# An encoder trunk on one core: a quarter of the opening's sums on another engine, and the gathering of tokens reordered

### Which function is being tuned?

```python
for l in range(2):
    mod = silu(c) @ w_ada[l] + b_ada[l]                 # 1024 -> 6 x 1024
    sh1, sc1, gt1, sh2, sc2, gt2 = split(mod, 6)
    h = rmsnorm(x, g_mix[l]) * (1 + sc1) + sh1
    x = x + gt1 * mixer(h)     # gated conv and latent attention; q and k are
                               # rms-normed per head, then rotated
    h = rmsnorm(x, g_ffn[l]) * (1 + sc2) + sh2
    x = x + gt2 * moe(h)       # top 2 of 16 experts of width 256, and a shared one
```

### Which lines change?

It has five parts.

1. Opening. Each chunk `ada` of layer 0 comes in two pieces as before, but the scale half has a signal of its own. Quarter 0 stays on TensorE. For quarters 1 to 3 VectorE multiplies the eight blocks of rows by silu(c) of their partition and adds them, in two chains (even and odd blocks), by halves of 256 columns: 18 instructions a quarter (`scale_first`). `first_columns` then multiplies the sums by a column of ones, which also sums over the partitions. The copies of ScalarE for these quarters go, and the slots are freed by VectorE's sums.
2. `angles` and the sine move behind the last quarter.
3. 18 filler turns come ahead of the wait for `c_ready` in the opening; the 12 in the attention entry go.
4. Attention entry: tile 0 is normed ahead of tile 1's sums.
5. Experts: blocks 10 and 11, the turns, blocks 12 to 15; group 2's blocks come behind `gate_up(2)`. ScalarE's and VectorE's order follows; VectorE's gating of `w_s_down` stays in step 1.

```diff
-    chunk(("ada", 0, i), [(C, 0, k * 2 * P, w_ada[...]) for k in range(2)],
-          ada_products_done(0, i + 1))
+    chunk(("ada", 0, i), [(C, 0, 0, shift), (C, 0, 2 * P, scale, first_scale_loaded[i])],
+          first_sums(0, 2 * i) if i else ada_products_done(0))
...
 # VectorE
+def scale_first(i):
+    w = slot(("ada", 0, i), C)
+    for k in range(2):
+        at = slice(k * 2 * P, (k + 1) * 2 * P)
+        acc = first_acc[:, i, at]
+        if k == 0:
+            ve.wait_ge(*loaded(("ada", 0, i)))
+        else:
+            ve.wait_ge(first_scale_loaded[i].sem, 16)
+        odd = first_odd[:, i, at]
+        for q in range(C):
+            a = odd if q % 2 else acc
+            if q < 2:
+                ins = nc.vector.tensor_scalar(a, w[:, q, at], c_act[:, q, 0:1], None, ALU.mult)
+            else:
+                ve.wait_ge(dve.sem, step[0] - 1)
+                ins = nc.vector.scalar_tensor_tensor(out=a, in0=w[:, q, at], scalar=c_act[:, q, 0:1],
+                                                     in1=a, op0=ALU.mult, op1=ALU.add)
+            step[0] += 1
+            ins.then_inc(dve.sem, 1)
+        ve.wait_ge(dve.sem, step[0])
+        nc.vector.tensor_tensor(acc, acc, odd, ALU.add).then_inc(first_sums.sem, 1)
+        ve.wait_ge(*first_sums(0, 2 * i - 1 + k))
 first_modulation(0)
 first_block(0)
-first_modulation(1)
-first_block(1)
-angles()
-for i in range(2, 4):
+for i in range(1, 4):
+    scale_first(i)
     first_modulation(i)
     first_block(i)
+angles()
...
+qk_mean_squares(0)
+norm_heads(0)
+qk_mean_squares(1)
 for t in range(T):
-    ve.wait_ge(*rstd_ready(l, 4 + t))
-    link(nc.vector.tensor_tensor(flat, flat, of_tile(rstd, t)..., ALU.mult))
+    if t:
+        link(norm_heads(t))
...
 if i == 1:
-    for n in range(C + 1, 2 * C, 2):
+    for n in range(C + 1, C + 4, 2):
         modulate_gathered(n, n % 4)
     for b in range(4):
         ...
+    for n in range(C + 5, 2 * C, 2):
+        modulate_gathered(n, n % 4)
...
+elif i == 2:
     for n in range(2 * C + 1, 3 * C, 2):
         modulate_gathered(n, n % 4)
...
 # TensorE
 turn(psum[:, 0, 0:C], c_rows).then_inc(c_psum.sem, 1)
+keep_busy(18, 7)
 pe.wait_ge(*c_ready(0))
...
 def first_columns(i):
-    pe.wait_ge(*first_row(0, i + 1))
+    pe.wait_ge(*(first_sums(0, 2 * i) if i else first_row(0)))
...
-    if i < 3:
-        first_products(i + 1)
     first_unit(i, 2)
...
-keep_busy(12, 7)
 pe.wait_ge(*qk_ready(l, T))
...
 if i < STEPS:
     gate_up(i)
+if i == 2:
+    gather_rest(2)
...
 if i == 1:
-    gather_rest(1, range(2, C))
+    gather_rest(1, range(2, 4))
     turn_weighted()
-    gather_rest(2)
+    gather_rest(1, range(4, C))
     pe.wait_ge(*weights_read(l, 4))
```

More of the change, by code:

```diff
@@ L219, in trunk @@
         ada_accs = (w_lat[:, 0:4 * BANK], part(3072, 4 * BANK))
+        first_acc = part(3072, 4, BANK)
+        first_odd = part(5128, 4, BANK)
         v_sb = part(9736, T, NH, VD)
@@ L308, in trunk @@
         pool = signal("pool_step_done")
-        ada_products_done = signal("ada_products_done", 4)
+        ada_products_done = signal("ada_products_done")
+        first_scale_loaded = [signal(f"first_scale{i}_loaded") for i in range(4)]
+        first_sums = signal("first_rows_scaled_and_summed", 6)
         ada_scaled = signal("ada_rows_scaled")
@@ L514, in trunk @@
             a = i * 2 * P
[L515 to L517 removed]
+            shift, scale = (w_ada[0, :, k * D + a:k * D + a + 2 * P].rearrange("(c p) n -> p c n", p=P) for k in range(2))
+            chunk(("ada", 0, i), [(C, 0, 0, shift), (C, 0, 2 * P, scale, first_scale_loaded[i])],
+                  first_sums(0, 2 * i) if i else ada_products_done(0))
             chunk(("first", i), [(2, 0, 0, w_in[0, a:a + 2 * P, o_cc:o_cc + FIRST_COLS]
@@ L566, in pieces_before @@
         def pieces_before(n):
-            return [q for i in range(n % RING, n + 1, RING) for q in chunks[i][0]]
+            return [q for i in range(n % RING, n + 1, RING) for q in chunks[i][0] if len(q) == 4]
         PRM = {}
@@ L631, in load @@
             def load(slot_at, pieces, signalled):
-                for rows, a, at, src in pieces:
+                for rows, a, at, src, *own in pieces:
                     if callable(src):
@@ L635, in load @@
                     dst = slot_at.rearrange("p (k n) -> p k n", k=rows)[:, a:a + src.shape[1], at:at + src.shape[2]]
-                    sp.dma_start(dst, src).then_inc(signalled.sem, 16)
+                    sp.dma_start(dst, src).then_inc((own[0] if own else signalled).sem, 16)
             experts = {}
@@ L1041, in _ @@
                             .then_inc(tanh_ready.sem, 1)
+                    if i == 2:
+                        for n in range(2 * C, 3 * C, 2):
+                            modulate_gathered(n, n % 4)
                     if i == 5:
@@ L1050, in _ @@
                         if i == 1:
-                            for n in range(C, 2 * C, 2):
+                            for n in range(C, C + 4, 2):
                                 modulate_gathered(n, n % 4)
                             read_turned()
-                            for n in range(2 * C, 3 * C, 2):
+                            for n in range(C + 4, 2 * C, 2):
                                 modulate_gathered(n, n % 4)
@@ L1316, in of_tile, with heads_of, qk_mean_squares @@
                     return v[:, t * 2 * NH:(t + 1) * 2 * NH]
-                for t in range(T):
+                def heads_of(t):
+                    return qk[:, t].rearrange("p a h d -> p (a h) d")
+                def qk_mean_squares(t):
                     ve.wait_ge(*qk_squares(l, t + 1))
```

42 lines of the change are left out of this document (20 added, 22 removed).

### What does the profiler show before the change?

How to read it: one execution, slowest core, us unless ns; L and a number is a source line. 1 busy time by engine, 2 the same in 40 slices (tenths; PEclk the granted TensorE clock), 3 DMA queues, 4 the chain that set the end, 5 groups by cost and what they waited for, 6 DMA issues and landing times.

```text
span 732.9 us, 9130 instructions
## 1 busy us (share of the span) xinstructions
PE 691.9 (94%) x3395; PEld 466.5 (64%) x3395; DVE 366.4 (50%) x735; ACT 155.4 (21%) x371; POOL 38.2 (5%) x35
## 2 busy tenths in 40 slices
PE   4999999999998998999789999999999999899986
PEld 2668788888746846434256878888875684643423
DVE  3203256757668755256262031867664375525625
ACT  2102242222002124111131112223220212411111
POOL 1000030011011000000000001200200000000000
PEclk9999999999999999999899999999999999999989
DMA  9999443687999778999999353367896918889993
GB/s 322 339 344 364 162 160 106 251 342 304 361 398 410 295 269 306 354 400 393 390 346 388 113 192 115 115 230 286 348 347 231 411 43 268 307 341 404 393 389 137
DMA packets 81622, 213.80 MB, mean 292 GB/s; under 512 B 7390, under 2 KB 16676, under 8 KB 76456
## 3 DMA queue, kind: packets, MB, share of 16 engines
q1 hardware_dynamic: 78448, 211.57, 76.9%
q10 hardware_dynamic: 3128, 1.63, 1.0%
HBM read 212.13 MB, written 1.05 MB: 291 GB/s over the span
## 4 chain that ended last, share of the span: by engine, by line
PE 76%; DMA 9%; DVE 7%; ACT 2%; SPq 2%; issue 2%; ACTq 1%; POOL 0%; DVEq 0%; POOLq 0%
PE psum L1832 23%; PE psum L2255 11%; PE psum L2104 7%; DMA ring<-in_w_e_up 6%; PE psum L1777 5%; PE psum L2284 4%; PE psum L2117 4%; PE psum L1908 4%; PE psum L2168 3%; PE psum L2299 3%; DMA ring<-in_w_o 2%; SPq L636 2%; PE psum L2209 2%; PE psum L2063 2%; PE psum L1956 2%
## 5 line engine op out<-in xcount | busy, mean ns | idle before, releaser
L1832 PE MATMUL psum<-hT,ring 128*128 128x256 f32 x768 | 169.9, 379 | 0.0
L1832 PEld LDWEIGHTS psum<-hT,ring 128*128 128x128 f32 x768 | 145.7, 190 | 20.5 <-issue 0.8
L2255 PE MATMUL psum<-ring,work 128*32 128x512 f32 (+2 forms) x448 | 89.2, 628 | 7.9 <-DMA ring<-in_w_e_up 7.8
L2255 PEld LDWEIGHTS psum<-ring,work 128*32 128x32 f32 (+2 forms) x448 | 28.9, 132 | 64.1 <-issue 53.0
L1832 PE MATMUL psum<-work,ring 128*128 128x256 f32 x256 | 56.2, 380 | 1.9 <-DVE work L1356 1.1
L2104 PE MATMUL psum<-ring,work 128*128 128x512 f32 (+1 forms) x160 | 56.2, 508 | 1.5 <-DMA ring<-in_w_o 1.5
L1777 PE MATMUL psum<-ident,work 128*128 128x128 f32 (+3 forms) x266 | 42.0, 289 | 14.3 <-DVE work L1170 6.5
L1832 PEld LDWEIGHTS psum<-work,ring 128*128 128x128 f32 x256 | 48.4, 190 | 10.0 <-DVE work L1356 2.0
L1777 PEld LDWEIGHTS psum<-ident,work 128*128 128x128 f32 (+3 forms) x266 | 31.2, 145 | 35.0 <-issue 23.3
L2284 PE MATMUL psum<-ring,work 128*32 128x512 f32 (+2 forms) x256 | 50.9, 596 | 0.0
L1372 DVE SCALAR_TENSOR_TENSOR work<-ring,c_act,work 128x2048 f32<-128x2048 f32 x21 | 49.6, 2362 | 2.2 <-DMA ring<-in_w_ada 2.0
(11 more groups left out here) (246 smaller groups left out, 778.9 us busy)
## 6 DMA issues: line engine op xcount, KB each, us to landing
ring<-in_w_ada SPq DMA_DIRECT2D x20, 2048.0 KB, 9.1
ring<-in_w_in SPq DMA_DIRECT2D x12, 2048.0 KB, 12.1
ring<-in_w_e_down SPq DMA_DIRECT2D x16, 1024.0 KB, 11.8
ring<-in_w_e_gate SPq DMA_DIRECT2D x64, 256.0 KB, 7.5
ring<-in_w_e_up SPq DMA_DIRECT2D x64, 256.0 KB, 7.9
ring<-in_w_e_down SPq DMA_DIRECT2D x32, 512.0 KB, 11.3
ring<-in_w_e_gate SPq DMA_DIRECT2D x24, 512.0 KB, 8.4
ring<-in_w_e_up SPq DMA_DIRECT2D x24, 512.0 KB, 10.1
```

Source lines behind the costliest of these rows:

```text
L1832: ins = nc.tensor.matmul(psum[:, b, m * S:(m + 1) * S], w[:, q, a + m * P:a + (m + 1) * P], src[:, q, :], start=q == 0, stop=q == k - 1)
L2255: ins = nc.tensor.matmul(psum[k * width:(k + 1) * width, 4 + i % 2, :] .rearrange("p (g n) -> p g n", g=2), gathered(q, i * P + k * width, ...
```

### How long did it take before?

| | us |
|---|---|
| median of 3 runs (lowest, highest) | 733.7 (733.16, 734.12) |
| the profiled execution's own time | 734.79 |
| its span | 732.9 |
| TensorE busy (3395 products) | 691.9, 94% |
| VectorE busy (735 instructions) | 366.4, 50% |
| ScalarE busy (371) | 155.4, 21% |
| GpSimd busy (35) | 38.2, 5% |
| read from memory | 212.13 MB, 291 GB/s over the span |

### What was predicted before the run?

TensorE was taken to bound the kernel, with three quarters of the chain of waits. Opening 5.6, attention 2.1 and experts 8.0 us sum to 15.7, giving 718.0 us against the median 733.7; range 711 to 725.

### Did it help?

New time over old: 0.9722, so faster.

The changed kernel takes 713.15 us (median of four runs, 712.28 to 714.2), the kernel before 733.62 (733.16 to 734.12) on the same chip: a ratio of 0.9722, 95% interval 0.9704 to 0.9739. That is 20.5 us, where 15.7 were forecast; 713.15 lies inside the range, 2.2 us above its low end. Two runs among the experiments, of 1193 and 4033 us, lie far outside all others and are left out of every median and ratio. The profiled execution took 712.4 (span 710.7), so from profile to profile the spans differ by 22.2 us, which the stages account for.

What follows compares the result with a forecast made beforehand.

Steps and rivals of the forecast that it cites:

- Opening, products: Opening: products of quarters 1 to 3 leave TensorE, 3 x 1.85 = 5.55 us, with VectorE's sums hidden under TensorE.
- Opening, 18 turns: Opening: filler turns before `c_ready` cost nothing and do not lift the clock; 0, bounds 0 and -5 us.
- Rival 1: Opening: the 18 turns or their sequel bring the high clock before 13.4 us; -5 more, 713 us; chance 0.15.
- Attention: Attention entry: norming tile 0 first gives -0.9 and -1.2 us in layers 0 and 1, with GpSimd's power at 4.28 us.
- Experts: Experts: TensorE's own path -0.8 us in both layers, earlier weights 3.0 and 5.0 us; sum -8.0, bounds -0.8 and -13.
- the cap: Experts' end: the stream of weights, by the last `w_e_down` piece's landing, limits the gain to 3.0 us in layer 0.
- the margin: Last `down`: layer 0's last piece lands at 374.2, just as wanted (372.49 + 1.8); in layer 1, 1 us to spare.
- The pause: Transfers before the fourth pass's weights stand still 2.8 and 4.4 us; issue 5.0 us earlier closes both.
- TensorE's own path: Experts: the new order's savings and waits (+0.9 for a copy, +0.3 at `shared_down`) sum to -0.4 us a layer.
- rival 2: Experts: the stream is no cap, as late landings come from transfers issued behind; experts give 12.5, 713.5 us; chance 0.12.
- Rival 3: Experts: the stream gives nothing, as a new pause opens where pass 5's weights wait for `down(1)`; 725.2 us; chance 0.15.
- Rivals 4 and 5: Opening: 4, VectorE is late, 721 us, chance 0.07; 5, chained `scale_first` steps don't overlap, kernel slower, chance 0.04.

Runs made afterwards that it cites:

- the combined kernel: Changed kernel plus 16 bridging filler turns in the opening, middle group gathered ahead of the turns, 24 turns before layer 0's shared weights: 710.73 us, ratio 0.9692.

### Why was the prediction right in direction and short in size?

*Opening, products.* Right in kind. The quarters repeat after 10.59 us where I said 10.8, no wait stands before `first_columns`, and VectorE's steps cost nearly what the earlier trace rows said: 0.31, 0.41 and 0.42 us. The three quarters give 6.15 us instead of 5.55. I had counted the products' 1.85 us only; taking them out also saves 0.2 us a quarter around them.

*Opening, 18 turns.* I took 0 between 0 and -5; it was -0.6 from profile to profile. The step that failed is the one from "stayed at the low level" before to the same level after, since the level did rise before the first products were done. The reading that the level "rises only behind the first dense units" was wrong too. In the kernel before it was high already at `first_columns` (1.02 us for its eight records, as after) and was lost at the same two pauses:

```profile
18.00:20.00 2.00, 0.92 (x7) 0.87 (x8) 0.87 (x3) 0.56 (x1) 0.00 (x0) 0.96 1.10 350
20.00:22.00 2.00, 2.00 (x6) 1.55 (x6) 0.00 (x0) 0.00 (x0) 0.00 (x0) 0.50 1.09 397
```

Rival 1 priced the early level at -5 and missed what followed: in ten of eleven profiles with open hand-overs the low level came back in the first units. The rule of the Trainium skill, "TensorE: Matmul & The Clock Gate", "Part 4: PE-mode transpose", that a transpose does not count for the clock as a product does, spoke for 0. The traces don't bear it out: the turns behind the 18 shorten to 3.74 us (2.86 in the combined kernel) with no product before them, and with turns in the gaps at 15 to 18 us the high level held in both profiles that had them.

*Attention.* The order was right, its size short, and the step was GpSimd's price. I kept 4.28 us because VectorE stays busy beside it. It was 3.47, the power no longer set anything, and the term became -1.4 and -1.85, close to the 1.4 and 1.7 that I had written down for 2.90 us. The Trainium skill, "SBUF — State Buffer", "SBUF: two separate sides", has such a GpSimd instruction and a VectorE one with two SBUF inputs shut each other out. The trace agrees for GpSimd's side: the power grows by 0.57 us beside a gain of 0.9 us and by 1.38 beside a norm of 1.75, never by more than the instruction that it meets. For VectorE's side it does not: the gains and rotations that run beside the power take what they take without it (1.84 and 1.43 us against 1.83 and 1.43). The 12 fillers cost nothing before, as I said, but would have cost 1.8 us after.

*Experts.* The mechanism was right: the transfers start 4.6 us earlier, and delaying them alone takes the gain back. Layer 0 was forecast at -3.0 and gave -5.4. The step that failed is the cap, "the last `w_e_down` piece, issued near 361.8, lands about 12.4 us later, at 374.2". In SP's queue of the kernel before, in order of time:

```profile
359.82 2.37 SPq L636 DMA_DIRECT2D ring<-in_w_e_down  x1
```

The instruction began at 359.82 and lasted until 362.2; the landing counts from its start, so the piece landed at 372.2. That is 2.0 us earlier than I had it and before the last `down` began, so the margin was 2 us, not 0.1. After the change the same reading gives 346.59 + 12.4 = 359.0, and the new wait of the last `down` ends at 359.03. The pause was mis-sized as well (2.8 us read from one landing and one issue, 5.5 lost by the rate over 8 us). With the rest of the pause and the new dip taken off, the last piece comes 3.4 us earlier behind the start of `gate_up(0)` (109.1 us, 112.5 before). These 3.4 and the 2.0 of margin are the 5.4. TensorE could use the margin because the shorter wait brought it back to the high level: 1.7 us in the 16 products, which I had named but given to the cap, and 1.0 more in the turns and additions behind them.

Layer 1 was forecast at -5.0 and gave -5.0, but by luck. The same two terms were off there, in opposite directions. The stream of weights moved by 2.9 us and not by 4.4: the last piece lands 108.9 us behind the start of `gate_up(0)`, 111.8 before. The margin was 2.3 us and not 1, since the piece landed 11.2 us behind 709.02, at 720.2, and was wanted at 720.67 + 1.8. The 2.9 and most of the 2.3 make the 5.0. Before, the issue of the piece and the last `down`:

```profile
709.02 1.21 SPq L636 DMA_DIRECT2D ring<-in_w_e_down  x1
720.67 3.64 PE L2284 MATMUL psum<-ring,work 128*32 128x512 f32 x32
```

and after:

```profile
688.82 1.21 SPq L640 DMA_DIRECT2D ring<-in_w_e_down  x1
700.27 1.92 PE L2321 MATMUL psum<-ring,work 128*32 128x512 f32 x16 [0.97 <-DMA ring<-in_w_e_down]
```

*TensorE's own path.* Near: the new wait is 0.97 us (forecast 0.9) and that ahead of `shared_down` 0.51 (0.3).

*Shared experts of layer 0.* No step. 1.6 us of the difference between the two profiles is the level of the clock behind an unchanged wait. It goes with the course of the opening's clock; whether the 18 turns bring it stays open. It is probably why the profiles differ by 22.2 us and the medians by 20.5.

*The rivals.* The stream was indeed a weak cap, as rival 2 said, though for another reason than spread landings: the last piece takes 12.4 us before and after. Rival 3's pause came and cost about 1.2 us. Rivals 4 and 5 did not come up; VectorE is late only where the clock is high early.

### What carries over to other kernels?

Read a landing from the start of its issue, and size a pause of the transfers by the rate over the whole dip, not by one landing and one issue. Work that only fills a wait has to be looked at again when the wait goes: the 12 turns cost nothing before the change and 1.8 us after. When an engine's wait decides the clock behind it, compare stages of several profiles before a difference of 1 to 2 us is put down to an edit. Where the profile names nobody for an engine's last wait, look for the instruction that ended just before it: here VectorE's, 0.10 us ahead.

### What did the runs show of the hardware that was not expected?

The level of the clock in the same stage differs from run to run of the same code: with 18 turns ahead of them, 21 turns took 4.70 us in three profiles and 2.9 to 4.1 in eight, and the 16 products behind the wait for the shared weights took 2.05 us or up to 3.6. Gaps of 0.8 and 1.1 us soon after an early rise were followed by 7 us at the low level in four profiles, and by none in another of the same opening. The two places are linked: of the twelve profiles without fillers at the second, the four that had those 7 us, and no others, were at the high level there.

In three of fourteen profiles TensorE stopped for 4.10, 3.73 and 1.82 us amid its filler turns between the layers, waiting for nothing that the profile shows. What it waited for stays open; it was not tried.
